# Swapping the halves of partial rotations by transfers within SBUF instead of constant products on TensorE

**Profile.** One profiled execution on the slowest core, in us unless ns is written; L12 is line 12 of the kernel. 1 busy time (PEld: TensorE's weight loads), 2 busy tenths in 40 slices (PEclk: granted clock), 3 DMA queues, 4 the chain that ended last, 5 costly groups with the idle time before them and its releaser, 6 DMA issues.

```text
span 4053.3 us, 68954 instructions
## 1 busy us (share of the span) xinstructions
PE 3724.1 (92%) x29136; PEld 2835.8 (70%) x29136; DVE 2177.3 (54%) x4110; ACT 863.4 (21%) x1734; POOL 556.3 (14%) x444
## 2 busy tenths in 40 slices
PE   7999986999979999999889998869999799999995
PEld 4566564996548888888655665549956488888884
DVE  2599745776164243434646997467751632434345
ACT  1345562332010000000013445623320100000000
POOL 0041100000012222222100410000000122222220
PEclk9999995999889999999999999879989899999998
DMA  2001100000111111112210110100002111111121
GB/s 113 27 26 37 50 17 6 4 4 26 68 58 42 42 42 42 43 51 85 71 50 21 32 37 22 40 1 4 4 25 73 54 51 43 42 42 42 42 84 53
DMA packets 43384, 163.68 MB, mean 40 GB/s; under 512 B 5056, under 2 KB 5072, under 8 KB 42720
## 3 DMA queue, kind: packets, MB, share of 16 engines
q1 hardware_dynamic: 27648, 100.68, 7.3%
q0 software_dynamic: 15456, 58.85, 4.0%
HBM read 135.07 MB, written 23.49 MB: 39 GB/s over the span
## 4 chain that ended last, share of the span: by engine, by line
PE 77%; DVE 16%; issue 3%; ACT 2%; POOL 1%; DMA 0%; DVEq 0%; ACTq 0%; POOLq 0%
PE ps L713 38%; PE ps L739 10%; PE ps L662 9%; PE ps L630 6%; DVE arena L1454 4%; PE ps L922 2%; PE ps L910 2%; PE ps L964 1%; DVE little L1484 1%; PE ps L935 1%; PE ps L674 1%; PE ps L640 1%; DVE arena L1351 1%; DVE arena L1358 1%; ACT arena L1238 1%
## 5 line engine op out<-in xcount | busy, mean ns | idle before, releaser
L713 PE MATMUL ps<-arena 128*128 128x261 f32 x4096 | 924.7, 383 | 5.7 <-POOL arena L549 2.9
L713 PEld LDWEIGHTS ps<-arena 128*128 128x128 f32 x4096 | 775.1, 189 | 135.1 <-issue 5.4
L662 PE MATMUL ps<-arena,ring 128*128 128x348 f32 x2304 | 705.1, 465 | 36.4 <-DVE arena L1330 18.9
L713 PE MATMUL ps<-arena,ring 128*128 128x261 f32 x3072 | 706.2, 385 | 21.3 <-DVE arena L1828 21.0
L713 PEld LDWEIGHTS ps<-arena,ring 128*128 128x128 f32 x3072 | 585.0, 191 | 122.3 <-issue 21.5
L662 PEld LDWEIGHTS ps<-arena,ring 128*128 128x128 f32 x2304 | 439.3, 193 | 300.9 <-issue 59.8
L739 PE MATMUL ps<-arena 64*64 64x64 f32 (+1 forms) x13600 | 476.7, 225 | 70.9 <-DVE arena L1535 43.3
L739 PEld LDWEIGHTS ps<-arena 64*64 64x64 f32 x13600 | 452.1, 136 | 91.6 <-issue 45.5
L1309 ACT ACTIVATE aux<-ps 128x522 f32<-128x522 f32 x64 | 38.8, 607 | 1535.0 <-PE ps L713 1535.0
L1396 DVE TENSOR_TENSOR arena<-aux,ps 128x522 f32<-128x522 f32 x160 | 111.8, 699 | 426.7 <-PE ps L713 426.2
L549 POOL TENSOR_TENSOR arena<-ring 128x512 f32<-128x512 f32 x128 | 172.1, 1344 | 1106.8 <-DMA ring<-units 1101.4
(11 more groups left out here) (228 smaller groups left out, 3669.2 us busy)
## 6 DMA issues: line engine op xcount, KB each, us to landing
ring<-units SPq DMA_DIRECT2D x192, 512.0 KB, 3.7
h_scratch<-arena POOLq DMA_DIRECT2D x24, 522.0 KB, 3.2
arena<-h_scratch POOLq DMA_DIRECT2D x24, 522.0 KB, 7.9
arena<-h_in POOLq DMA_DIRECT2D x16, 522.0 KB, 10.9
out<-arena POOLq DMA_DIRECT2D x8, 522.0 KB, 3.2
arena<-att_scratch POOLq DMA_DIRECT2D x2, 2080.0 KB, 9.1
att_scratch<-arena POOLq DMA_DIRECT2D x16, 256.0 KB, 3.0
aux<-rope POOLq DMA_DIRECT2D x2, 1044.0 KB, 12.4
```

The lines of the kernel that those rows point to most:

```text
L662: ins = mm(ps[:, b + s, 0:SW], ring[:, r * D + k * P:r * D + (k + 1) * P], tile(U0, k)[:, slice_(s)], start=(k == 0), stop=(k == KT - 1))
L713: ins = mm(acc_at(n)[:, s], lhs[:, k * P:(k + 1) * P], rhs(k)[:, s * HALF:(s + 1) * HALF], start=(k == 0), stop=(k == KT // 2 - 1))
```

**Timings so far.**

| | before |
|---|---|
| median of 3 runs | 4056.33 us (4054.54 to 4059.51) |
| the profiled execution's own time, its span | 4055.09 us, 4053.3 us |
| mean granted TensorE clock | 0.945 of full speed |
| TensorE matmuls busy | 3724.1 us (92%) |
| VectorE, ScalarE, GpSimd busy | 2177.3, 863.4, 556.3 us |
| chain that ended last, by engine | PE 77%, DVE 16%, issue 3%, ACT 2%, POOL 1% |
| weight load of 512 KB, issue to landing | 3.7 us (median of 192) |
| residual load of 522 KB from the scratch, issue to landing | 7.9 us (median of 24) |
| VectorE's threshold update (L1484) at 235.68 us, GpSimd idle; at 245.47 us, GpSimd at work | 0.23 us; 2.24 us |
| matmuls of `turn` (L683), 10 turns in each of 2 layers | 120 records, 456 ns each at the median |

**Reference program.**

```python
def _partial_rope(t, cos, sin):
    ...
    t1 = t[..., : ROT_DIM // 2]
    t2 = t[..., ROT_DIM // 2: ROT_DIM]
    return jnp.concatenate([t1 * c - t2 * s, t2 * c + t1 * s, t[..., ROT_DIM:]], axis=-1)

    # in _mixer, z = u @ w_in_l
    q = _partial_rope(q.reshape(Bn, T, A_HEADS, HEAD_DIM), cos, sin)
    c = _rmsnorm(ckv, kv_norm)
    k_att = _partial_rope(c @ w_uk, cos, sin)
    v_att = c @ w_uv
    qi = _partial_rope(qi.reshape(Bn, T, IDX_HEADS, IDX_DIM), cos, sin)
    ki = _partial_rope(_layernorm(ki, idx_g, idx_b), cos, sin)

    # in _dsa_attention, for each block of 128 queries
    logits = jnp.einsum('bqhd,bsd->bqhs', qib, ki)
    score = jnp.einsum('bqh,bqhs->bqs', wib, jax.nn.relu(logits))
    _, idx = lax.top_k(score, topk)          # 256 keys
    s = jnp.einsum('bqhd,bqkd->bqhk', qb, ks) * scale
```

**Change tried.** The eight products with `rot` in a layer go, with `rot` itself and ScalarE's copies of five of them. In their place SyncE's queue, between its weight loads, copies 8 partitions at a time within SBUF: four transfers for each tile, of 8 rows of 1044 float32 values, put the swapped halves into one of two buffers, whose other rows VectorE clears at the start of each layer. The sign moves into the table of sines. VectorE's rotation of qi0 moves behind the normalisation of ki, and all three of its rotations read SBUF alone. Each swap stands at a fixed place in SyncE's order (`ROPES`: behind the load of that unit) and waits there for its tile and its buffer.

```diff
@@ -73,7 +73,7 @@
-CONSTS = dict(ident=P, ones=P, blockmean=P, center=P, rot=P, causal=P, ident2=CH, strict=CH, inv0=CH, inv0t=CH,
+CONSTS = dict(ident=P, ones=P, blockmean=P, center=P, causal=P, ident2=CH, strict=CH, inv0=CH, inv0t=CH,
               levels=(LEVELS - 1) * CH, incl=CH, nincl=CH, reset=ZW, shifts=31, eps=2)
@@ -88,9 +88,13 @@
-ITEMS = ("u0", "u1", "center", "u2", "kivar", "rot_qi0", "u3", "rot_qi1", "rot_ki", "u4", "u5", "u6", "csq", "u7", "u8",
-         "key", "val", "u9", "rot_q0", "rot_q1", "u10", "rot_q2", "rot_q3", "u11", "rot_key",
-         *(f"u{n}" for n in range(12, NZ)))
+ITEMS = ("u0", "u1", "center", "u2", "kivar", "u3", "u4", "u5", "u6", "csq", "u7", "u8", "key", "val",
+         *(f"u{n}" for n in range(9, NZ)))
+ROPES = {"qi0": 5, "qi1": 6, "ki": 7, "q0": 10, "q1": 11, "q2": 12, "q3": 13, "key": 14}
+ROPE = {name: j for j, name in enumerate(ROPES)}
+ON_DVE = 3
 TRI = {name: n % 2 for n, name in enumerate(ITEMS)}
@@ -178,12 +182,6 @@
     put("center", (row == col) - same / HEAD)
-    rot = np.zeros((P, P), np.float32)
-    for h in (0, HEAD):
-        for j in range(8):
-            rot[h + 8 + j, h + j] = -1.0
-            rot[h + j, h + 8 + j] = 1.0
-    put("rot", rot)
     put("causal", np.where(col <= row, 0.0, MASKED))
@@ -205,7 +203,7 @@
         cos[h:h + 8, :T] = np.cos(ang).T
-        sin[h:h + 8, :T] = np.sin(ang).T
+        sin[h:h + 8, :T] = np.sin(ang).T if h % HEAD else -np.sin(ang).T
     return c, np.concatenate([cos, sin], axis=1)
@@ -285,7 +283,7 @@
             "tri0", "tri1", "virt_done", "stage_in", "omm_ready", "ki_sq", "ki_root", "ki_normed", "csq_ready", "c_root",
-            "c_ready", "turned", "roped", "pool_done", "var_ready", "wi_ready",
+            "c_ready", "swapped0", "swapped1", "idx_roped", "swap_clear", "roped", "pool_done", "var_ready", "wi_ready",
             "idx_in", "logit_ready", "relu_ready", "relu_used",
@@ -423,6 +421,10 @@
+        def swapped(l, name):
+            j = ROPE[name]
+            return 64 * (len(ROPES) // 2 * l + j // 2 + 1)
         def virt_at(l, name):
@@ -481,6 +483,24 @@
+            def swap(l, name, j):
+                if j < 2:
+                    sp.wait_ge(S["swap_clear"], l + 1)
+                if name == "ki":
+                    sp.wait_ge(S["ki_normed"], l + 1)
+                else:
+                    item = dict(qi0="u1", qi1="u2", q0="u6", q1="u7", q2="u8", q3="u9", key="key")[name]
+                    sp.wait_ge(tri(item), tri_out(l, item))
+                if 2 <= j < 2 + ON_DVE:
+                    sp.wait_ge(S["idx_roped"], ON_DVE * l + j - 1)
+                if j >= 2 + ON_DVE:
+                    sp.wait_ge(S["roped"], (len(ROPES) - ON_DVE) * l + j - 1 - ON_DVE)
+                x = key if name == "key" else z(Z_KI) if name == "ki" else z((Z_QI if name[:2] == "qi" else Z_Q) + int(name[-1]))
+                for h in (0, HEAD):
+                    for a, b in ((0, 8), (8, 0)):
+                        sp.dma_start(rope_tmp[j % 2][h + a:h + a + 8], x[h + b:h + b + 8]).then_inc(S[f"swapped{j % 2}"], 16)
             for at in range(DEPTH * UNITS):
@@ -490,6 +510,9 @@
                 sp.dma_start(ring[:, k * D:(k + 1) * D], units[source(at)]).then_inc(landed[k], 16)
+                for name, j in ROPE.items():
+                    if at % UNITS == ROPES[name]:
+                        swap(at // UNITS, name, j)
@@ -523,9 +546,10 @@
-                def rope_on_pool(name, x, j):
+                def rope_on_pool(name, x):
+                    j = ROPE[name]
                     tmp = rope_tmp[j % 2]
-                    pool.wait_ge(S["turned"], w.next("turned"))
+                    pool.wait_ge(S[f"swapped{j % 2}"], swapped(l, name))
                     nc.gpsimd.tensor_tensor(tmp, tmp, ax("sin"), ALU.mult).then_inc(S["pool_done"], 1)
@@ -551,13 +575,13 @@
                 add_shifted(3)
-                rope_on_pool("rot_q0", z(Z_Q), 0)
-                rope_on_pool("rot_q1", z(Z_Q + 1), 1)
+                rope_on_pool("q0", z(Z_Q))
+                rope_on_pool("q1", z(Z_Q + 1))
                 add_shifted(10)
-                rope_on_pool("rot_q2", z(Z_Q + 2), 2)
-                rope_on_pool("rot_q3", z(Z_Q + 3), 3)
+                rope_on_pool("q2", z(Z_Q + 2))
+                rope_on_pool("q3", z(Z_Q + 3))
                 add_shifted(11)
-                rope_on_pool("rot_key", key, 4)
+                rope_on_pool("key", key)
                 for n in range(12, NZ):
@@ -834,11 +858,7 @@
                 pe.wait_ge(S["small_in"], 32 * (l + 1))
-                turn(l, "rot_qi0", const("rot"), z(Z_QI))
                 unit(l, 3)
-                turn(l, "rot_qi1", const("rot"), z(Z_QI + 1))
-                pe.wait_ge(S["ki_normed"], l + 1)
-                turn(l, "rot_ki", const("rot"), z(Z_KI))
                 unit(l, 4)
@@ -877,18 +897,8 @@
                 unit(l, 9)
-                out_of(l, "u6")
-                turn(l, "rot_q0", const("rot"), z(Z_Q))
-                out_of(l, "u7")
-                turn(l, "rot_q1", const("rot"), z(Z_Q + 1))
                 unit(l, 10)
-                out_of(l, "u8")
-                turn(l, "rot_q2", const("rot"), z(Z_Q + 2))
-                out_of(l, "u9")
-                turn(l, "rot_q3", const("rot"), z(Z_Q + 3))
                 unit(l, 11)
-                out_of(l, "key")
-                turn(l, "rot_key", const("rot"), key)
                 for n in range(12, NZ):
@@ -1120,15 +1130,6 @@
-            def turned_out(l, name, j):
-                act.wait_ge(S["virt_done"], virt_at(l, name))
-                if j >= 2:
-                    act.wait_ge(S["roped"], 5 * l + j - 1)
-                go(thirds(rope_tmp[j % 2]), banks(tri_bank(name)), ACT.Copy).then_inc(tri(name), 1)
-                act.wait_ge(tri(name), tri_out(l, name))
-                act.sem_inc(S["turned"], 1)
             def act_factors(w, i, odd):
@@ -1209,15 +1210,10 @@
                 plain(l, 9)
-                turned_out(l, "rot_q0", 0)
-                turned_out(l, "rot_q1", 1)
                 sign_counts(l, 9)
                 shifted(l, 10)
-                turned_out(l, "rot_q2", 2)
-                turned_out(l, "rot_q3", 3)
                 sign_counts(l, 10)
                 shifted(l, 11)
-                turned_out(l, "rot_key", 4)
                 sign_counts(l, 11)
@@ -1359,12 +1355,13 @@
-            def rope(l, name, x, tmp):
-                dve.wait_ge(S["virt_done"], virt_at(l, name))
-                v.tensor_tensor(thirds(tmp), banks(tri_bank(name)), thirds(ax("sin")), ALU.mult).then_inc(tri(name), 1)
+            def rope(l, name, x):
+                j = ROPE[name]
+                tmp = rope_tmp[j % 2]
+                dve.wait_ge(S[f"swapped{j % 2}"], swapped(l, name))
+                do(v.tensor_tensor(tmp, tmp, ax("sin"), ALU.mult))
                 do(v.tensor_tensor(x, x, ax("cos"), ALU.mult))
-                dve.wait_ge(tri(name), tri_out(l, name))
-                do(v.tensor_tensor(x, x, tmp, ALU.add))
+                v.tensor_tensor(x, x, tmp, ALU.add).then_inc(S["idx_roped"], 1)
@@ -1618,16 +1615,20 @@
                 do(v.memset(arena[:, Z0:Z0 + NZ * ZW].rearrange("p (k n) -> p k n", n=ZW)[:, :, W:ZW], 0.0))
+                for tmp in rope_tmp:
+                    do(v.memset(tmp, 0.0))
+                dve.sem_inc(S["swap_clear"], 1)
                 ki = z(Z_KI)
-                rope(l, "rot_qi0", z(Z_QI), rope_tmp[0])
                 dve.wait_ge(S["ki_root"], l + 1)
...
                 dve.sem_inc(S["ki_normed"], 1)
-                rope(l, "rot_qi1", z(Z_QI + 1), rope_tmp[1])
-                rope(l, "rot_ki", ki, rope_tmp[0])
+                rope(l, "qi0", z(Z_QI))
+                rope(l, "qi1", z(Z_QI + 1))
+                rope(l, "ki", ki)
+                dve.wait_ge(S["idx_roped"], ON_DVE * (l + 1))
                 dve.wait_ge(S["wi_ready"], w.next("wi_ready"))
```

**Effect.** New time over old: 0.9962, so close to no change.

The changed kernel took 0.9962 of the time of the kernel before (95% interval 0.9951 to 0.9974): of 4056.33 us that is 15.4 us less (10.5 to 19.9). In the rounds of this comparison the kernel before took 4066.57 us at the median (12 runs, 4053.2 to 4071.9), the changed one 4048.11 us (12 runs, 4036.6 to 4053.17); both spread by more than ten microseconds, so the ratio is the measure. Forecast were 23.3 us less, more than this interval holds.

The account below looks back on a forecast made before the run. VectorE's 31-step search, needing ScalarE's counts, was taken to set the stage's end. 6.1 us ahead of the logits and the 4.06 us wait make 10, plus 1 to 4; two layers at 11.5 give 23 us: 4033 us, range 4022 to 4046.

Parts of the forecast that it names:

- 6.1 us a layer ahead of the logits: Before the index logits: half of two index query turns' 3.52 us, plus 4.4 us between projections 3 and 4, are saved.
- The index key swapped and rotated before projection 4 ends: Tightest transfer: halves leave after projection 3, near 104 us, rotated by near 118 us, with some 6 us to spare.
- The forecast's landing: For the index key's swap ahead of the logits, transfers were taken to land like a weight load, in 3.7 us.
- VectorE's wait of 4.06 us for ScalarE: In the search, VectorE's 4.06 us wait for ScalarE's counts nearly goes once two turns and a copy are removed.
- Early rotations of q0 and q1: GpSimd's first two query rotations move ahead of the search or into its start, bringing 1 to 4 us more.
- The five later products: Later turns on TensorE, which already waits for the search there; their removal was to count no further.

**Why the prediction was right in direction and too large in size.**

The main cause of the gain: three products of the index rotations stood in TensorE's path ahead of the index logits, and their removal brings 6 us a layer. The main cause of the gap to the forecast: GpSimd's rotations of q0 and q1 hold VectorE up wherever both engines work. The change moved them from the search to the time ahead of it, so what the search saved was lost again ahead of it. With these two rotations left out the stage from the first projection to ScalarE's last counts became 13.0 us shorter over both layers.

Counted from the start of that stage, before and after the change:

| | layer 0 | layer 1 |
|---|---|---|
| projection 5 starts | 6.1 us earlier | 5.8 us earlier |
| from there to the first count of the search | 8.9 us longer | 8.9 us longer |
| the search, first count to ScalarE's last | 10.1 us shorter | 8.8 us shorter |

The middle stretch took 79.9 us before the change. It took 79.9 us again with the two rotations left out, with them held until projection 9 is done, and with only the index rotations by transfers. It took 88.8 us with the change and 88.8 to 88.9 with only q0 to q3 and the key by transfers, the two kernels in which the rotations run early.

- **6.1 us a layer ahead of the logits, for the three index products and the wait between projections 3 and 4: right.** Projection 5 of layer 0 started at 119.69 us for 125.70 before. With the index rotations alone by transfers, the stage got 12.0 us shorter over both layers, nearly all of the 12.9 us that the whole change brought.
- **The index key swapped and rotated before projection 4 ends: right.** Its four transfers were issued from 104.89 us, VectorE went on at 109.27, and the rotated key was there at 114.1, ahead of projection 4's end at 118.5. The forecast's landing, 3.7 us like a weight load, was close enough; some 4 us were left and not 6.
- **VectorE's wait of 4.06 us for ScalarE goes with two products and a copy, which with the 6.1 us makes 10 us a layer: this step failed.** The wait read as idle time to be had, but GpSimd's rotation of q0 was running for all of it. The timeline of the kernel before:

```profile
240.45 2.40 POOL L529 TENSOR_TENSOR arena<-arena,aux 128x1044 f32<-128x1044 f32 x1 [129.52 <-ACTq L1130]
...
242.81 2.40 POOL L531 TENSOR_TENSOR arena<-arena,aux 128x1044 f32<-128x1044 f32 x1
...
244.69 0.54 DVE L1482 TENSOR_TENSOR little<-little 128x7 f32<-128x7 f32 x1 [4.06 <-ACT arena L1120]
```

  VectorE's wait ended at 244.69, and GpSimd had worked since 240.45. With the changed kernel's rotation of q0 held until projection 9, its place before, the wait was 1.0 us, but four small VectorE operations took 2.28 to 2.43 us beside GpSimd, one more than in the same place before. The search was 2.1 us shorter than before in layer 0 and 0.2 us in layer 1, where 4.06 us were forecast for each. The forecast also took layer 0's wait for both layers; in layer 1 it had been 2.48 us.
- **Early rotations of q0 and q1 bring 1 to 4 us more: this step failed.** The forecast took the time ahead of the search as free. VectorE was adding up the logits there: its seven causal adds (the causal mask, added block by block) took 8.43 us for 2.12, and the search started at 208.47 us for 205.56, though the logits began 6 us earlier. With those two rotations left out the search started at 199.17 us. What the early place cost ahead of the search, it gave back in the search: with the rotations held behind projection 9 the stage was within 0.2 us of the change's, over both layers.
- **The five later products count no further: right.** With only q0 to q3 and the key by transfers the ratio was 0.9992 (0.9983 to 1.0002). With the index rotations by transfers in both kernels and GpSimd's rotations behind projection 9, the search took 216.9 us a layer without the five products and 217.3 and 217.4 us with them.
- **The size.** The sum took 5.5 of its 11.5 us a layer from the search: the wait and about 1.5 of the 1 to 4 us. Late start and shorter search together came out at about 0.5: 12.9 us over both layers on the stage, and 15.4 us (10.5 to 19.9) by the ratio, for 23. The rest of what single traces show goes with TensorE's clock: the stretch from attention to the recurrence of layer 1 took 255.07 us at a mean clock of 0.79 with the change and 245.32 at 0.82 before, with the same instructions.

On VectorE and GpSimd, the Trainium skill, page "SBUF — State Buffer", section "Who interferes with whom", says that a VectorE instruction with two SBUF inputs contends with a GpSimd instruction that reads SBUF, and that the contention is an exclusive lock. The traces agree: a causal add, which reads two tiles from SBUF, took 0.29 us at the median and up to 2.43 us beside GpSimd, whose own operations, over 1044 values a row, took 2.39 to 2.44 us there. Beside VectorE's sums over the index heads, two of GpSimd's operations took longer as well, 2.57 and 2.72 us.

**What to carry to other kernels.**

When a change lets work on GpSimd start earlier, ask what VectorE does in that time: here the same six operations a layer cost the stage about 6.5 us, in the search or ahead of it alike. Before counting a wait as time to be had, look in the timeline at what other engines did during it; this one hid a collision that came out as soon as the wait was gone. And when several products leave an engine, count only those on the path: three of eight gave 12.0 of the 12.9 us on the stage.

**What the runs showed of the hardware.**

- A VectorE operation on 2 columns, 0.17 us by itself, lasted 2.28 us beside a GpSimd operation of 2.39 us, while VectorE's counts with an accumulator kept their time beside GpSimd: in the kernel before, the count over 384 columns that started at 252.57 us, with GpSimd at work from 252.46, took 0.61 us, as it did with GpSimd idle.
- Each of the small transfers within SBUF took 0.62 us of SyncE's queue at the median (64 records), so the four of a swap took it for 2.6 us and more, where the one load of 512 KB took 0.33 us. In layer 0's projections of the changed kernel TensorE waited for no transfer.
- Runs of one kernel differ by as much as the change brings, and the granted clock with them: the changed kernel took 4036.6 us at a mean clock of 0.947 and 4053.05 us at 0.940. The stretch from attention to the recurrence, the same code in all six kernels, took about 223 or 231 us in layer 0 (mean clock 0.84 or 0.82) and 245 to 246 or 255 us in layer 1 (0.81 to 0.82, or 0.79). Why the clock fell in one run and not in another was not tried.
